# Gate matrix in the first pass over U: every second group's outer products leave PSUM by VectorE in place of ScalarE

### Which function is being tuned?

```python
s = jnp.einsum('thcd,hcnd->thcn', q, lp['peer_keys'])
sv, si = lax.top_k(s, PEER_TOPK)                 # 16 of 128 keys, twice per head
...
e = i1 * N_KEYS + i2                             # expert = (key, key), 128 x 128
gate = jax.nn.softmax(cv, -1)
act = jax.nn.gelu(jnp.einsum('td,thkd->thk', hb, lp['peer_u'][e]))
return jnp.einsum('thk,thkd->td', gate * act, lp['peer_v'][e])
```

### What does the change do?

The groups with an odd number are taken by VectorE with `tensor_copy`, the even ones by ScalarE as before. One semaphore becomes two, one for each engine. VectorE takes a group after its `make_hot` and `part_u` of the step.

```diff
+        def on_dve(g):
+            return g % 2 == 1
+
+        def gates_in(g):
+            r, b = g * GRAN % TB, 2 + 2 * (g % 3)
+            return (G[g // per_chunk % 2][:, :, r:r + GRAN].rearrange("p n t -> p t n"),
+                    k.ps[:, b:b + 2, :].rearrange("p b (t n) -> p (b t) n", n=N_KEYS))
...
 # SyncE, before the store of a chunk
-                        sp.wait_ge(taken, g + 1)
+                        sp.wait_ge(taken_act, (g + 1) // 2)
+                        sp.wait_ge(taken_dve, (g + 1) // 2)
...
 # TensorE, spread_gates
-                    pe.wait_ge(taken, g - 2)
+                    pe.wait_ge(taken_dve if on_dve(g - 3) else taken_act, (g - 3) // 2 + 1)
...
 # ScalarE
-                nc.scalar.activation(G[s % 2][:, :, r:r + GRAN].rearrange("p n t -> p t n"),
-                                     k.ps[:, b:b + 2, :].rearrange("p b (t n) -> p (b t) n", n=N_KEYS), ACT.Copy).then_inc(taken, 1)
+                dst, src = gates_in(g)
+                nc.scalar.activation(dst, src, ACT.Copy).then_inc(taken_act, 1)
...
                 for g in gates_at.get(j - 2, ()):
-                    take_gates(g)
+                    if not on_dve(g):
+                        take_gates(g)
...
 # VectorE
+            def take_gates(g):
+                dve.wait_ge(spread, g + 1)
+                s = g // per_chunk
+                if s >= 2:
+                    dve.wait_ge(g_stored[s % 2], 16 * (s // 2))
+                dst, src = gates_in(g)
+                nc.vector.tensor_copy(dst, src).then_inc(taken_dve, 1)
...
                 for g in gates_at.get(j, ()):
                     make_hot(g)
                 step()
+                for g in gates_at.get(j - 2, ()):
+                    if on_dve(g):
+                        take_gates(g)
```

More of the change, by code:

```diff
@@ L2192, in search_stage @@
         (rounded, parted, up, dots_laid, loaded, scored, copied, lowered, exped, placed, numbered, chosen, turned, laid, chain,
-         both_made, a_made, b_made, weighted, spread, taken) = k.sems(
+         both_made, a_made, b_made, weighted, spread, taken_act, taken_dve) = k.sems(
             ctx, "rounded", "parted", "up", "dots_laid", "loaded", "scored", "copied", "lowered", "exped", "placed", "numbered",
-            "chosen", "turned", "laid", "chain", "both_made", "a_made", "b_made", "weighted", "spread", "taken")
+            "chosen", "turned", "laid", "chain", "both_made", "a_made", "b_made", "weighted", "spread", "taken_act", "taken_dve")
         block = ctx.enter_context(nc.Block())
+        def on_dve(g):
[4 more added lines that the diff above has]
+                    k.ps[:, b:b + 2, :].rearrange("p b (t n) -> p (b t) n", n=N_KEYS))
         @block.sync
@@ L2334, in take_gates @@
                     act.wait_ge(g_stored[s % 2], 16 * (s // 2))
-                r = g * GRAN % TB
-                b = 2 + 2 * (g % 3)
-                nc.scalar.activation(G[s % 2][:, :, r:r + GRAN].rearrange("p n t -> p t n"),
-                                     k.ps[:, b:b + 2, :].rearrange("p b (t n) -> p (b t) n", n=N_KEYS), ACT.Copy).then_inc(taken, 1)
+                dst, src = gates_in(g)
+                nc.scalar.activation(dst, src, ACT.Copy).then_inc(taken_act, 1)
             for j in range(2):
```

### Where does the old version spend its time?

One profiled execution on the slowest core, in us unless ns is written; L12 is line 12 of the kernel. 1 busy time (PEld: TensorE's weight loads), 2 busy tenths in 40 slices (PEclk: granted clock), 3 DMA queues, 4 the chain that ended last, 5 costly groups with the idle time before them and its releaser, 6 DMA issues. The chain is left out here.

```text
span 2849.0 us, 51519 instructions
## 1 busy us (share of the span) xinstructions
PE 2557.2 (90%) x20574; PEld 2158.9 (76%) x20574; DVE 1438.1 (50%) x3163; ACT 1047.8 (37%) x1851; POOL 890.6 (31%) x782
## 2 busy tenths in 40 slices
PE   7986887997857998799999888799999999999999
PEld 6985874885536978799999877676777777777768
DVE  3356444315744223479999855344444444444444
ACT  2123111124622120234444466544444444445442
POOL 0000000000000000001111455477777777777740
PEclk9988997996877999999999999899999999999999
DMA  3210002422111121155656544799999999999961
GB/s 120 82 35 22 4 5 89 126 73 89 47 50 67 53 89 30 60 179 184 185 183 184 154 163 173 278 342 338 341 350 344 363 337 364 341 339 344 367 234 48
DMA packets 208071, 511.23 MB, mean 179 GB/s; under 512 B 31970, under 2 KB 100322, under 8 KB 206370
## 3 DMA queue, kind: packets, MB, share of 16 engines
q1 hardware_dynamic: 151522, 340.04, 35.6%
q0 software_dynamic: 56320, 167.98, 16.1%
HBM read 463.49 MB, written 48.56 MB: 180 GB/s over the span
## 5 line engine op out<-in xcount | busy, mean ns | idle before, releaser
L2368 POOL TENSOR_TENSOR wide<-wide,sif 128x2048 f32<-128x2048 f32 (+1 forms) x10 | 52.7, 5266 | 1557.4 <-DVE wide L2484 1557.4
L2627 POOL DMA_INDIRECT dots<-dots,place x320 | 368.7, 1152 | 125.7 <-issue 97.2
L2631 POOL DMA_INDIRECT v_row<-in_peer_v,expert x320 | 364.2, 1138 | 97.5 <-issue 97.5
L2765 DVE TENSOR_TENSOR v_lo<-v_raw,v_hi 128x1024 fp32r<-128x1024 f32 x128 | 157.2, 1228 | 370.7 <-ACT v_hi L2711 370.7
L2233 PE MATMUL ps<-h_hi,u_hi 128*128 128x320 f32 x1024 | 321.3, 314 | 12.1 <-DVE u_lo L2390 12.1
L2233 PE MATMUL ps<-h_lo,u_hi 128*128 128x320 f32 x1024 | 317.3, 310 | 0.0
L2233 PE MATMUL ps<-h_hi,u_lo 128*128 128x320 f32 x1024 | 317.1, 310 | 0.0
L2653 PE MATMUL ps<-h_hi,u_hi 128*128 128x256 f32 x1024 | 299.4, 292 | 11.4 <-DVE u_lo L2760 11.4
L2653 PE MATMUL ps<-h_lo,u_hi 128*128 128x256 f32 x1024 | 291.1, 284 | 0.0
L2653 PE MATMUL ps<-h_hi,u_lo 128*128 128x256 f32 x1024 | 290.8, 284 | 0.0
L2653 PEld LDWEIGHTS ps<-h_hi,u_hi 128*128 128x128 f32 x1024 | 196.7, 192 | 86.7 <-issue 70.0
(11 more groups left out here) (497 smaller groups left out, 5302.1 us busy)
## 6 DMA issues: line engine op xcount, KB each, us to landing
u_raw<-in_peer_u SPq DMA_DIRECT2D x256, 512.0 KB
v_raw<-in_peer_v SPq DMA_DIRECT2D x128, 512.0 KB, 6.1
dots<-dots SPq DMA_DIRECT2D x128, 160.0 KB, 1.8
g<-gate_matrix SPq DMA_DIRECT2D x32, 512.0 KB, 9.9
wt<-in_w_in SPq DMA_DIRECT2D x24, 512.0 KB, 3.6
pages<-in_cmp_pages SPq DMA_DIRECT2D x64, 128.0 KB, 2.0
kv_pages<-in_sel_pages SPq DMA_DIRECT2D x64, 128.0 KB, 2.0
wt<-in_w_zg SPq DMA_DIRECT2D x16, 512.0 KB, 3.6
```

The source lines that it names most:

```text
L2368: nc.gpsimd.tensor_tensor(hot4, hot4, which, ALU.mult).then_inc(numbered, 1)
L2627: nc.gpsimd.indirect_dma_start(dots[:, s:s + 1], None, dots_flat, bass.IndirectOffsetOnAxis(f.place[:, s:s + 1], 0)).then_inc(d_got[s % SL ...
L2631: nc.gpsimd.indirect_dma_start(v_row(s), None, v_rows, bass.IndirectOffsetOnAxis(f.expert[:, s:s + 1], 0)).then_inc(v_got[s % SLOTS], 16)
L2765: nc.vector.tensor_tensor(v_lo[:, j % 2], v_raw[:, j % RV], v_hi[:, j % 2].bitcast(F32), ALU.subtract).then_inc(v_parted, 1)
```

### What were the times without the change?

| quantity | value |
|---|---|
| median of three runs | 2856.55 us |
| profiled execution, its own time | 2850.82 us |
| its span | 2849.0 us |
| stretch 1630 to 1810 us (gate matrix): PE busy | 147.11 us |
| same stretch: ACT busy | 121.90 us |
| same stretch: POOL busy | 90.14 us |
| same stretch: DVE busy | 89.41 us |
| same stretch: granted clock, DMA share | 0.94, 0.48 |
| `take_gates` on ACT, 32 copies | 60.9 us, 1.95 us each |
| `make_hot` on DVE: one wide compare, then four small ones | 1.22 us, then 1.11 us |
| `weigh` on ACT, four small ones | 1.28 us |
| `part_u` on DVE | 1.23 us |
| DVE `u_lo` waiting for ACT `u_hi` in the stretch | 80.9 us, 20 times |
| ACT `weigh` waiting for DVE `make_hot` in the stretch | 48.9 us, 27 times |
| ACT `u_hi` waiting for the load of `u_raw` in the stretch | 5.0 us, 6 times |

### What was predicted before the run?

The prediction took a loop through ScalarE, VectorE and the store and load queue to bound the gate matrix. Each period grows by 2c + 0.2, or 2.6 to 4.1 us, seven by 18 to 29 us: 2878 us, range 2864 to 2890.

### Did it help?

Slower: a run takes 0.79% more time than it did.

The kernel took 2872.89 us (median of 12 runs, 2863.73 to 2881.32) against 2852.39 us of the kernel before on the same chip (12 runs): the ratio is 1.0079, with a 95% interval of 1.0062 to 1.0096, or 20.5 us more. The profiled execution has a span of 2869.9 us, 20.9 us more than before.

What follows compares the result with a forecast made beforehand.

Steps and rivals of the forecast that it cites:

- That no engine is full and a loop sets the pace: Gate matrix, 180 us: TensorE busy 147, ScalarE 122, VectorE 89; a loop through both copying engines and queue, period 23.9 us.
- That the second group's copy gains nothing on ScalarE and costs its full length on VectorE: One copy per chunk: on ScalarE within 3.8 us before a rounding awaiting the load; on VectorE inside the loop, costing c.
- That the chunk's last copy, and store and load with it, come later by a rounding and a rest: Chunk's end: on VectorE the copy, 2.07 us on ScalarE, waits for rounding (1.05 us) and rest (1.15 us) first.
- The growth of a chunk, 2c + 0.2 us with c for one copy on VectorE: Per period of the gate matrix loop: c + (1.05 + 1.15 + c - 2.0), claimed as 2.6 to 4.1 us more.
- The number of periods, seven: Gate matrix loop: seven periods, each growing by 2.6 to 4.1 us, claimed to add 18 to 29 us.
- The rival way, to a faster kernel: Gate matrix: ScalarE's queue sets the pace, TensorE follows; half of 31 us returns, about 2841 us; chance of faster 0.08.

### Why was the prediction right, and where its sum was not?

**Main cause.** Where the gate matrix is made, the kernel's pace is a serial loop: ScalarE rounds a tile of U, VectorE makes the rest and writes one-hot rows, ScalarE weighs and copies, and at the chunk's end a store of 2 MB goes out ahead of the load of a U tile, whose landing ScalarE waits for. The change puts two copies of 1.91 us a chunk into VectorE's part of that loop. Of the two it takes out of ScalarE's part, one only makes ScalarE wait longer for the load. The other was the chunk's last; on VectorE it comes behind one more rounding and rest, and the store and the load with it. A chunk grew from 24.0 to 28.0 us, six chunks from 145.75 to 167.45, and the kernel by 20.5 us (ratio 1.0079, interval 1.0062 to 1.0096). With the load issued ahead of the store and the copies still on VectorE, a chunk took 23.3 us and the kernel 0.9981 of the time before (0.9963 to 0.9999).

**That no engine is full and a loop sets the pace: right.** ScalarE was busy for 121.9 us of 180 and yet bound the loop by the order of its work. Taking 16 copies off it, 31 us, gained nothing, and the chunk grew by 4.0 us.

**That the second group's copy gains nothing on ScalarE and costs its full length on VectorE: right.** On ScalarE it was one of two copies, 3.8 us together, ahead of a rounding that waited for the load anyway (0.39 us before, 4.61 after); on VectorE it stood ahead of the compares. Moved behind them, where VectorE had waited 3.0 us for ScalarE, it gave 1.8 us a chunk back (28.0 to 26.2 us), and the kernel stood at 1.0050 (1.0029 to 1.0070).

**That the chunk's last copy, and store and load with it, come later by a rounding and a rest: right.** With this copy alone on VectorE a chunk took 26.1 us, 2.1 more than before, where a rounding of 1.05, a rest of 1.15 and a copy of 1.91 in place of ScalarE's 2.0 make 2.1; the kernel stood at 1.0049 (1.0026 to 1.0072).

**The growth of a chunk, 2c + 0.2 us with c for one copy on VectorE: right, with c at the upper end.** The prediction had left c between 1.22 and 1.95 us. It is 1.91, so the term is 4.0 us, and the traces show 4.0. The lower bound came from an instruction that reads 1024 elements of PSUM and writes two, and so didn't tell what the strided write costs. A row of ScalarE in the kernel before would have: it copies twice as many elements out of PSUM and writes them densely, in 1.87 us, where its strided copies of 1024 take 1.95 and 1.96.

```profile
L2306 ACT ACTIVATE wide<-ps 128x2048 f32<-128x2048 f32 x4 | 7.5, 1869 | 0.0
```

The Trainium skill, in "Advanced Engine Details and Errata", section "SBUF Cachelines", states that accesses which each fall on another line of 16 bytes pay a penalty; these writes are 128 bytes apart, and the trace agrees, on ScalarE by the two times above, though no run wrote the same copy without the stride.

**The number of periods, seven: wrong.** Of the seven distances between stores only five grew in full, by 3.8 to 4.3 us. The sixth grew by 1.4 (24.10 to 25.48): the last tile of U is rounded before the chunk's last copy, so that copy waits for no further rounding and rest. The seventh holds no tile of U and didn't grow (9.68 to 9.38). The first chunk, which the sum left out, lost 2.0 us. Seven times 4.0 would be 28 us; the distances show 21.4. That the forecast of 21.5 us more came out near the measured 20.5 is luck: seven chunks with the middle of c's range give 23.6 us, the forecast lay under that for no reason given, and c was too low where the count was too high.

**The rival way, to a faster kernel: not taken.** It said that if ScalarE's queue and not the load set the pace, half of ScalarE's 31 us would come back, for about 2841 us. Even with the load issued ahead of the store in both kernels, a chunk took 23.3 us with the copies on VectorE and 23.2 with all on ScalarE. ScalarE's wait for loads is down to 1.9 us there in all, so the load no longer sets the pace, and the gain still doesn't come: both engines work in turn in the same loop, VectorE's copy following its rest and ScalarE waiting for the compares behind it, and it doesn't matter which of them copies.

**The load behind the store.** Issued 0.4 us behind the store, the load kept ScalarE waiting until 8.3 us after its issue before the change and 8.4 after it, and the stores themselves took 7.2 us to land; with the load issued ahead of the store, ScalarE's waits for loads fell from 29.8 to 1.9 us. The Trainium skill, in "DMA: Bandwidth & Descriptors", section "Queues, rings and completion order", says that each DMA engine consumes the descriptors of a ring in order. By that rule the load's descriptors stand behind the 2 MB, and the traces agree.

### What carries over to other kernels?

Work moved off the busier engine gains only what the path loses: before moving it, follow one period of the steady loop through every engine and the queue, and see whether the old place was followed by a wait (then nothing is gained) and whether the new place is ahead of something that another engine waits for (then all of it is paid). If what moves later is the last piece that a store waits for, and a load stands behind that store, the load's consumer pays too. Put such a piece into an idle time of the new engine, and issue the loads that are needed soon ahead of stores that must wait. Count the periods that really hold the whole loop, as the first and the last ones may lack a part of it.

### What did the runs show of the hardware that was not expected?

VectorE gained nothing over ScalarE at a transposing copy out of PSUM: 1.91 us against 1.94 for 128 x 1024 elements written 128 bytes apart. Dense writes take about half as long for an element: ScalarE copies 2048 elements out of PSUM in 1.87 us, and rounds 1024 from SBUF to SBUF in 1.05.

TensorE's granted clock over 1660 to 1780 us fell with its waits and came back with them, as the windows of the kernel before, the kernel after and the kernel after with the load ahead show (columns: stretch, length, busy time and instructions of PE, PEld, DVE, ACT and POOL, granted clock, DMA share, GB/s):

```profile
1660.00:1780.00 120.00, 98.94 (x674) 94.75 (x672) 62.83 (x115) 79.47 (x130) 62.78 (x80) 0.93 0.48 172
```

```profile
1660.00:1780.00 120.00, 88.53 (x565) 85.56 (x566) 67.64 (x111) 56.46 (x107) 50.43 (x68) 0.86 0.40 140
```

```profile
1660.00:1780.00 120.00, 100.87 (x705) 98.34 (x704) 83.98 (x128) 63.80 (x121) 61.06 (x81) 0.94 0.52 182
```

The mean of the granted clock went from 0.93 to 0.86 and back to 0.94, between the levels of 1.2 and 2.4 GHz. It doesn't set the loop's pace: with the second group's copy moved behind the compares it is 0.86 too, and a chunk 1.8 us shorter.
